# Sparse attention of a prompt: value products of two key blocks in the two halves of one output bank

### What does this kernel compute?

```python
score = jnp.where(adm, score, -jnp.inf)
sel_score, sel = lax.top_k(score, k_top)            # k_top = 256
...
logits = jnp.einsum('btkgd,btnkd->btkgn', qg, k_sel).astype(jnp.float32) * (HEAD_DIM ** -0.5) + bias
logits = jnp.where(valid[:, :, None, None, :], logits, -jnp.inf)
p = jax.nn.softmax(logits, axis=-1).astype(v_sel.dtype)
out = jnp.einsum('btkgn,btnkd->btkgd', p, v_sel)    # the product that is changed
```

### Which lines change?

Value products are held back until there are two of a group (or the group's last block has come), and are then issued one behind the other: even key blocks accumulate in partitions 0 to 63 of the output bank, odd ones in 64 to 127. The join at the end of a group is now a matmul with two identity matrices stacked in `join`, which adds the two halves while it turns them. `pT` has five buffers in place of three, and the finish of a group comes one tick later.

```diff
--- before.py
+++ after.py
@@ -853,7 +853,7 @@
 
         two = range(2)
         GH = HA // KVA
-        NQ, NTB, NR, NPT, LAG, FLAG = 3, 2, 3, 3, 2, 4
+        NQ, NTB, NR, NPT, LAG, FLAG = 3, 2, 3, 5, 2, 5
         KINDS = ("index", "head")
         keys = {"index": sb("k_index", [P, 1, SEQ], F32R), "head": sb("k_head", [P, KVA, SEQ], F32R)}
         v = sb("v", [P, NT, KVA * HD])
@@ -871,7 +871,8 @@
         relu = [sb(f"relu{i}", [P, BANK]) for i in range(NR)]
         probs = [sb(f"probs{i}", [P, GH, SEQ]) for i in two]
         pT = [sb(f"pT{i}", [P, BANK]) for i in range(NPT)]
-        outT = [sb(f"outT{i}", [HD, BANK]) for i in two]
+        outT = [sb(f"outT{i}", [P, BANK]) for i in two]
+        join = sb("join", [P, HD])
         mixed = [sb(f"mix{i}", [P, GH, HD]) for i in range(4)]
         cmax = [sb(f"cmax{i}", [P, 6]) for i in range(GH)]
         nmax = [sb(f"nmax{i}", [P, 1]) for i in range(GH)]
@@ -964,6 +965,9 @@
             b = ticks[k]["turn"] if 0 <= k < len(ticks) else None
             return b[0] if b and b[1] == groups[b[0]][0] else None
 
+        def halves_used(x):
+            return HD if groups[x][0] == 0 else P
+
         def head_unit(x, j, c):
             return a0[x] + j * len(head_chunks(groups[x][0])) + c
 
@@ -1005,6 +1009,8 @@
             rel = d["rel_t"]
             sp.dma_start(near[:, :, :], bass.AP(tensor=rel.tensor, offset=REL0 - P, ap=[[HA * RELW - 1, P], [RELW, HA], [1, 2 * P]])).then_inc(ev("near_in"), 16)
             sp.dma_start(ident[:, :], d["consts"][:, C_ID:C_ID + P]).then_inc(ev("ident_in"), 16)
+            for a in two:
+                sp.dma_start(join[a * HD:(a + 1) * HD, :], d["consts"][0:HD, C_ID:C_ID + HD]).then_inc(ev("join_in"), 16)
             load_v(0)
             load_q("head", 1, 1)
             load_q("index", 0, indexed[0])
@@ -1088,24 +1094,33 @@
                 pe.wait_ge(ev("v_in", kb // 4), 16)
                 if kb == 0 and x >= 2:
                     pe.wait_ge(ev("outT_out"), x - 1)
-                pe.matmul(ps_o[x % 2][0:HD, :], v[:, kb, m * HD:(m + 1) * HD], pT[n % NPT][:, :], start=(kb == 0), stop=(kb == t)).then_inc(ev("weighed"), 1)
+                half = slice(kb % 2 * HD, kb % 2 * HD + HD)
+                pe.matmul(ps_o[x % 2][half, :], v[:, kb, m * HD:(m + 1) * HD], pT[n % NPT][:, :], start=(kb < 2), stop=(kb >= t - 1)).then_inc(ev("weighed"), 1)
 
             def finish(x):
                 pe.wait_ge(ev("outT_out"), x + 1)
                 if x:
                     pe.wait_ge(ev("mixed_out"), x)
+                pe.wait_ge(ev("join_in"), 32)
+                r = halves_used(x)
                 for j in range(GH):
-                    tr = pe.transpose(ps_f[:, j * HD:(j + 1) * HD], outT[x % 2][:, j * P:(j + 1) * P], ident[0:HD, 0:HD])
-                tr.then_inc(ev("joined"), 1)
+                    mm = pe.matmul(ps_f[:, j * HD:(j + 1) * HD], outT[x % 2][0:r, j * P:(j + 1) * P], join[0:r, :], start=True, stop=True)
+                mm.then_inc(ev("joined"), 1)
 
             pe.wait_ge(ev("ident_in"), 16)
+            waiting = []
             for k, tick in enumerate(ticks):
                 for a in tick["qk"]:
                     score_unit(a)
                 if tick["turn"]:
                     turn(*tick["turn"])
-                if k >= LAG and ticks[k - LAG]["turn"]:
-                    weigh(*ticks[k - LAG]["turn"])
+                b = ticks[k - LAG]["turn"] if k >= LAG else None
+                if b:
+                    waiting.append(b)
+                    if len(waiting) == 2 or b[1] == groups[b[0]][0]:
+                        for b in waiting:
+                            weigh(*b)
+                        waiting = []
                 if group_ended(k - FLAG) is not None:
                     finish(group_ended(k - FLAG))
 
@@ -1147,7 +1162,8 @@
                 act.wait_ge(ev("weighed"), b0[x + 1])
                 if x >= 2:
                     act.wait_ge(ev("joined"), x - 1)
-                act.copy(outT[x % 2][:, :], ps_o[x % 2][0:HD, :]).then_inc(ev("outT_out"), 1)
+                r = halves_used(x)
+                act.copy(outT[x % 2][0:r, :], ps_o[x % 2][0:r, :]).then_inc(ev("outT_out"), 1)
 
             def halve(t, i):
                 w, p = (t + 1) * P, t % 2
```

### What does the profiler show before the change?

How to read it: one execution, slowest core, us unless ns; L and a number is a source line. 1 busy time by engine, 2 the same in 40 slices (tenths; PEclk the granted TensorE clock), 3 DMA queues, 4 the chain that set the end, 5 groups by cost and what they waited for, 6 DMA issues and landing times. The chain is left out here.

```text
span 4919.4 us, 56872 instructions
## 1 busy us (share of the span) xinstructions
PE 4268.2 (87%) x20062; PEld 3271.9 (67%) x20062; DVE 2392.9 (49%) x4716; ACT 2009.3 (41%) x3516; POOL 188.4 (4%) x224
## 2 busy tenths in 40 slices
PE   7997979997577888898789967797999999999998
PEld 6897967776334444442244535687989898989887
DVE  5322247776587777851134522343434352525354
ACT  4111126665576777752222312223334242424243
POOL 0000000000110000000000000010000000000000
PEclk9998989998688889897689978898999999999999
DMA  4344353331411010001165447565444354444454
GB/s 135 100 135 122 118 151 78 78 78 34 109 49 44 24 39 20 20 7 28 29 205 190 141 109 147 165 204 175 154 137 168 127 169 135 146 155 151 148 163 146
DMA packets 478509, 557.84 MB, mean 113 GB/s; under 512 B 95433, under 2 KB 388177, under 8 KB 473981
## 3 DMA queue, kind: packets, MB, share of 16 engines
q1 hardware_dynamic: 461122, 497.73, 33.3%
q0 software_dynamic: 17120, 56.65, 4.0%
HBM read 444.45 MB, written 109.83 MB: 113 GB/s over the span
## 5 line engine op out<-in xcount | busy, mean ns | idle before, releaser
L2199 DVE TENSOR_TENSOR w_lo<-w_raw,w_hi 128x2048 fp32r<-128x2048 f32 x192 | 440.2, 2293 | 643.3 <-ACT w_hi L2164 629.2
L2164 ACT CAST w_hi<-w_raw 128x2048 fp32r<-128x2048 f32 x192 | 366.7, 1910 | 568.1 <-PE ps_y L2149 541.1
L2128 PE MATMUL ps_u<-h_hi,w_hi 128*128 128x384 f32 (+1 forms) x1536 | 505.9, 329 | 48.9 <-DMA h_lo<-h2lo 27.0
L2130 PE MATMUL ps_u<-h_hi,w_lo 128*128 128x384 f32 (+1 forms) x1536 | 503.4, 328 | 0.0
L2129 PE MATMUL ps_u<-h_lo,w_hi 128*128 128x384 f32 (+1 forms) x1536 | 503.3, 328 | 0.0
L2147 PE MATMUL ps_y<-w_hi,hid_hi 128*128 128x512 f32 x1088 | 423.5, 389 | 0.6 <-DVE w_lo L2199 0.4
L2149 PE MATMUL ps_y<-w_hi,hid_lo 128*128 128x512 f32 x1088 | 423.4, 389 | 0.0
L2148 PE MATMUL ps_y<-w_lo,hid_hi 128*128 128x512 f32 x1088 | 423.3, 389 | 0.0
L332 PE MATMUL ps_u<-hT_hi,wi_hi 128*128 128x436 f32 (+1 forms) x920 | 341.7, 371 | 46.7 <-DVE o_lo L494 29.9
L334 PE MATMUL ps_u<-hT_hi,wi_lo 128*128 128x436 f32 (+1 forms) x920 | 335.9, 365 | 0.0
L333 PE MATMUL ps_u<-hT_lo,wi_hi 128*128 128x436 f32 (+1 forms) x920 | 335.7, 365 | 0.0
(11 more groups left out here) (261 smaller groups left out, 8209.7 us busy)
## 6 DMA issues: line engine op xcount, KB each, us to landing
w_raw<-in_w_up SPq DMA_DIRECT2D x96, 1024.0 KB, 5.3
w_raw<-in_w_down SPq DMA_DIRECT2D x96, 1024.0 KB, 4.9
k_rows_b<-in_cache_b_k SPq DMA_DIRECT2D x32, 1024.0 KB, 11.9
v_rows_b<-in_cache_b_v SPq DMA_DIRECT2D x32, 1024.0 KB, 5.3
part_hi<-o_hi SPq DMA_DIRECT2D x68, 218.0 KB, 2.0
part_lo<-o_lo SPq DMA_DIRECT2D x68, 218.0 KB, 2.2
wi_raw<-in_w_in SPq DMA_DIRECT2D x18, 512.0 KB, 4.3
mx<-mixed SPq DMA_DIRECT2D x17, 512.0 KB, 6.5
```

Of the source, the lines that this page charges most:

```text
L2128: pe.matmul(out, w_hi[s][:, c], h_hi[:, k, 0:w], start=(k == 0), stop=False)
L2130: mm = pe.matmul(out, w_lo[s][:, c], h_hi[:, k, 0:w], start=False, stop=(k == KD - 1))
L2164: act.copy(w_hi[i % 2][:, :], raw[i % RAW][:, :]).then_inc(ev("w_hi"), 1)
L2199: nc.vector.tensor_tensor(w_lo[i % 2][:, :], raw[i % RAW][:, :], w_hi[i % 2][:, :].bitcast(FP32), ALU.subtract)\
```

### How long did it take before?

| what | before |
|---|---|
| median of 3 runs | 4916.42 us (4905.27 to 4925.78) |
| the profiled execution: time, span | 4921.45 us, 4919.4 us |
| PE busy | 4268.2 us (87%) |
| DVE busy | 2392.9 us (49%) |
| ACT busy | 2009.3 us (41%) |
| value products in the sparse phase | first at 1251.2 us, last at 2254.8 us of the span |

### Did it help?

Faster: a run takes 0.81% less time than it did.

The changed kernel takes 4876.46 us (median of 5 runs, 4875.17 to 4879.84) against 4916.42 us before: 40 us less, a ratio of 0.9919 with a 95% interval of 0.9905 to 0.9933. The profiled execution's span is 4873.1 us against 4919.4.

A forecast was written before the change was run, and what follows sets the result against it. TensorE was taken as the busiest engine in sparse attention, setting the pace alone only near the end. Pairs save 72 us, the join's 15.9 us about double, net 56; half, 28 us, gives 4,888 us, range 4,850 to 4,925.

The forecast's parts named there:

- the two halves at work at once: Value products in sparse attention: if both array halves work at once, three pass times of four remain, 0.43 us less.
- the passes still go in order A1, A2, B1, B2: only A2 and B1 can lie side by side: Pair of value products: one pass time (0.43 us) and one change (0.13) saved; 128 x 0.56 = 72 us.
- halves that do not overlap: Strongest way to the other side: pairs save 17 us, the join takes 16 back, 4,930 us; chance of slower 0.12.
- fewer changes between kinds of matmul: TensorE's value products: each pair gives back one change between kinds of matmul, about 0.13 us; 17 us over the pairs.
- a delay of score products: In the no-overlap case, holding products back a tick delays score products that VectorE waits for: 4,930 us.
- turning the sum back per head at a group's end: Join at a group's end: a true product of two passes where a transpose had one; its 15.9 us about double.
- The deeper pT ring and the later finish should hide: Five pT buffers and later group finish in sparse attention: should hide, except one tick at the end.
- nearly all counts in the last 160 us, most is swallowed earlier, and half arrives in all: Of net 56 us of TensorE, waits for VectorE and ScalarE swallow most before the last 160 us; half, 28 us, taken.
- the sum had: TensorE time saved on value products in the forecast's sum: 128 x 0.56 = 72 us, before the join's cost.
- the full overlap: Case in which the two halves overlap fully: kernel at 4,860 us.

### Why was the prediction right, and where it was off?

The main cause of the 40 us is that the value products of two neighbouring key blocks run at the same time when they go to the two halves of the output bank. With pairs issued in the same way but both products sent to one half, the kernel took 4937.06 us instead of 4876.46: the overlap is worth 61 us, and all else in the change costs 21.

- That the time falls, by about 0.6% (forecast 4,888 us, range 4,850 to 4,925; measured 4,876): right in direction and inside the range. That the gain comes from the two halves at work at once, in part swallowed by waits, was right too; the sizes were off in the steps below.
- That of a pair of products A and B, each of two passes, "the passes still go in order A1, A2, B1, B2: only A2 and B1 can lie side by side": this step failed. The trace shows two passes starting together at 2089.76 us and the other two from 2090.24. Two pass times of four remain, not three. A pair takes 1.00 us where two products in a row took 1.87 and two apart 2.00, so it spares up to 1.00 us and not 0.56. TensorE's busy time in these products fell by 319.4 - 185.7 = 133.7 us and not by 72. The Trainium skill, "TensorE: Matmul & The Clock Gate", Part 3, gives a pack of matmuls the duration of one plus about 4 ns for each further tile; the trace agrees, with 1.08 us for a pair and 1.07 for one product.
- That TensorE would gain next to nothing from halves that do not overlap: right. With the halves alternating but each product issued alone, transposes and score products between them, a product took 1.00 us and the kernel 4939.89. With pairs in one half, fewer changes between kinds of matmul took 19 us off TensorE's busy time in these products (17 forecast), and the time was 4937.06 (4,930 forecast, with a delay of score products as the reason; the dearer join and the later finish, below, cover the loss).
- That turning the sum back per head at a group's end, as a true product that joins the two halves, would double in cost, 16 us more: too small. As a product of two passes it took 46.3 us against 15.9, 30 us more. With a one-pass turn in its place, which leaves the odd key blocks out of the output, the kernel took 4862.68 us, so the second pass and the join's larger size cost 14 us of the measured time.
- "The deeper pT ring and the later finish should hide": wrong for the finish. With only the finish put back to its old place, the changed kernel took 4863.62 us; the kernel before with the deeper ring and the later finish alone took 5.5 us more than without (95% interval 0.5 to 10). Between fixed points of the program, both comparisons make the sparse phase about 7 us longer. Why stays open: TensorE's waits for ScalarE's copy of the sum grew by 17 us in both, but its waits for the copies of the turned probabilities fell by 11 and 18. The two costs, 14 us and about 7, cover the 21 us.
- That of TensorE's saving nearly all counts in the last 160 us, most is swallowed earlier, and half arrives in all: the half was good, the split too sharp. Of the 114 us that the overlap alone took off TensorE's busy time (300.1 - 185.7), 61 arrived. With overlap only in the last four query tiles the kernel took 4901.83 us. A pair there is worth 0.68 us of the 0.89 that it spares TensorE, an earlier one 0.35 of 1.06. In the kernel with the change the stage up to the mask of tile 13 seems to gain only 7.7 us, because the costs fall there too: with the overlap taken away that stage was 23 us longer than before the change, and the last one as long as before.

The forecast came close to the measured time partly by luck, as misses cancelled: the products gave 62 us more of TensorE's time than the sum had, the join took 14 us more, and the later finish, put at nothing but a tick at the end, took about 7 us. Half of what was really spared, 133.7 - 30.4 = 103 us, would have given 4,865 us. For the full overlap the prediction had named 4,860 us; the join beyond its forecast, at half, and the later finish come to about 14 of the 16 us between that and 4,876.

Not all of TensorE's saving arrived. From 1,500 to 1,600 us its busy time fell from 76.39 to 72.22 us, VectorE's stayed at 82, and the granted clock fell from 0.88 to 0.80 of full speed, a larger share of the time at the lower of its two levels (1.2 and 2.4 GHz). The same 1,088 transposes of the probabilities took 187.2 us instead of 181.6. What the clock took from the end was not measured by itself.

### What carries over to other kernels?

Products with 64 output rows can be issued two by two into the two halves of the output bank, and here a pair cost what one cost, 1.00 us; but they had to follow one another directly, as halves alone (4939.89 us) or pairs alone (4937.06) left the kernel slower than before. Price what has to be added for it (the sum over the halves, later buffers and later ends of groups) in the same rows as the saving: here it took back a third of the 61 us. Before and after compared by stage show only the net of the two; a kernel with the gain alone taken away tells them apart.

### What did the runs show that was not expected?

A float32 product appears as two passes, and when two products go to different halves, their passes run two by two, as it seems first beside first and second beside second (from 2089.76 and from 2090.24 us), though each product is one matmul in the kernel's code. Neither slows the other: the first two passes together took 0.65 us where one had 0.64, and four weight loads were done in 0.20 us where the two of a single product took 0.19. The Trainium skill, "TensorEngine Tiling (Array Packing)", Key Properties, says that different tiles can load and multiply in parallel; this trace agrees, with 1.00 us for a pair against 1.86 with both in one half.
